# Gate and up of the second and third feed-forward as seven block products per chunk

## Chip, core and metric

One core of a Trainium2 chip runs one program: TensorE (PE in the rows), VectorE (DVE), ScalarE (ACT), GpSimd (POOL), and SyncE (SP), whose queue issues nearly all transfers. The metric is the device time of one execution in microseconds, the median of three runs.

## The reference, cut to what matters

Two two-layer transformer blocks of width 1024 on 256 tokens, in float32. Four sublayers are feed-forwards; the change concerns the one of the first block's second layer and the dense one of the second block:

```python
h = rms_norm(x, norm_ffn[i]) * (1.0 + sc2) + sh2
gt, up = jnp.split(h @ w_gate_up, 2, axis=-1)     # w_gate_up: 1024 x 5632
y = (jax.nn.silu(gt) * up) @ w_down               # w_down: 2816 x 1024
x = x + g2 * y
```

The shifts, scales and gates (sh2, sc2, g2 and others) are `cond @ ada_w + ada_b`, a 1024 x 6144 product per layer, called the modulation below. That of the next layer is worked out during a feed-forward.

## The kernel before

Activations lie with features on the 128 partitions and tokens along the columns: `xT` holds the residual, `hT` the normed input, each as 8 blocks of 128 features. Weights come in panels through a ring of four places of 4096 columns (2 MB each). SP issues them in the order of use; a panel waits until the panel four before it has been used (`panel_used`, `load` at L488). TensorE signals a panel as used with the first matmul that follows it (`mm`, L634 to L640).

**Second and third feed-forward before** (`ffn_scaled` on TensorE L853, VectorE L2022, ScalarE L3000). Gate and up are cut into eleven chunks, each with one panel of 256 gate and 256 up columns. In a chunk, TensorE works on two items of 128 gate and 128 up features: eight matmuls each, the weights loaded, 257 columns streamed. The input is `scaled_x`, the residual scaled by the gains but not yet by the tokens' root mean square; its 257th column is the shift. So TensorE need not wait for the norm. VectorE multiplies gate and up by `root_row`, ScalarE takes silu with the shift's part as bias, and VectorE makes the product (`gated_item`) into `act_t`. The first item also carries the norm's sums (`norm_sum` L718, `norm_spread` L734).

After each chunk follows one slice of the modulation. VectorE accumulates a panel of 512 columns in eight steps over the features (`ada_acc` L1881; the line of the steps in the rows is that of a helper, L1858, and L1895 for the first). TensorE sums over partitions in four small matmuls (`ada_sum` L704, waiting for `acc_ready`), and VectorE picks the columns out in three small operations (`ada` L1905). Chunks 1 to 10 run in a hardware loop; then eight down panels follow, 22 matmuls each.

**The first feed-forward** has 512 tokens, and its ten chunks are already block products (`block_products` L925): a 2 x 2 scheme with seven products in place of eight, sums of weight blocks (`blk_s`) and of token blocks, and results put together by VectorE. There VectorE makes the weight sums itself (`sum_blocks`). Its last six down panels use the scheme as well (`down_products` L889), and there GpSimd makes the weight sums, four additions of 128x1408 per pair of panels (L3536 to L3543).

The order of work is written out by hand: each engine has its own program, and semaphores join them. Helpers carry many rows' lines: `mm` L640, `turn` L649, `stt` L1858, `tt` L1861, ScalarE's `ac` L2927.

## Time and profile before

| | us |
|---|---|
| median of three runs | 2333.03 (2331.19 to 2333.99) |
| profiled execution | 2332.66 |
| its span | 2330.8 |
| TensorE busy | 2238.9 (96%) |
| VectorE busy | 1097.8 (47%) |
| ScalarE busy | 422.6 (18%) |
| GpSimd busy | 109.3 (5%) |

The span is the profiled execution from its first to its last recorded instruction, 1.9 us shorter than the execution's own time. Starts are counted from the span's start. A busy time in a merged row covers all its instructions. An instruction's time includes what it stood blocked after its start. The second feed-forward's chunks lie between about 1027 and 1187 us, the third's between about 1394 and 1555.

### The profile page before, as it was taken

The numbers are of one execution on the slowest core, as the hardware profiler recorded it, in microseconds if no ns is written. First come the engines' busy times: TensorE is split into PE (matmuls) and PEld (weight loads), VectorE is DVE, ScalarE is ACT, GpSimd is POOL, SyncE is SP. The second block draws the span as 40 slices with busy tenths as digits, with TensorE's granted clock in tenths as the row PEclk, the third lists the DMA queues.
The fourth block names the chain that finished last, engine by engine and source line by source line (L and its number), as shares of the span: only waits on it lengthen the run. The fifth ranks groups of instructions, "written<-read, shape, count | busy, mean of one in ns | idle before, by whom it ended". The sixth has DMA issues, their size and how long they took to land.

```text
span 2330.8 us, 39293 instructions
## 1 busy us (share of the span) xinstructions
PE 2238.9 (96%) x16782; PEld 1615.7 (69%) x16782; DVE 1097.8 (47%) x2189; ACT 422.6 (18%) x1013; POOL 109.3 (5%) x103
## 2 busy tenths in 40 slices
PE   6999999999999999899999999999998989999997
PEld 3444454478886887588888578888775866666665
DVE  3686464488886345846642656650434420000001
ACT  2311251100000012720000240000432311111101
POOL 0210210000001320000000000000012000000000
PEclk9999999999999999999999999999999989999999
DMA  9434522245445224048884427885441258888894
GB/s 325 173 123 156 169 69 73 72 146 199 161 148 157 75 76 151 1 139 291 291 241 143 145 90 248 290 269 168 156 157 61 80 183 316 324 324 324 324 337 170
DMA packets 306361, 428.14 MB, mean 184 GB/s; under 512 B 11747, under 2 KB 167010, under 8 KB 305946
## 3 DMA queue, kind: packets, MB, share of 16 engines
q1 hardware_dynamic: 303412, 422.55, 53.1%
q10 hardware_dynamic: 2790, 3.26, 0.4%
q8 instruction: 125, 2.05, 0.4%
q14 instruction: 34, 0.28, 0.0%
HBM read 424.55 MB, written 1.13 MB: 183 GB/s over the span
## 4 chain that ended last, share of the span: by engine, by line
PE 90%; DVE 5%; ACT 2%; issue 1%; SPq 1%; DMA 1%; DVEq 0%; ACTq 0%
PE banks L640 76%; PE banks L935 3%; ACT mem L2927 1%; PE banks L649 1%; DVE mem L1861 1%; PE banks L1655 1%; PE banks L1053 1%; DVE mem L1854 1%; PE banks L1486 1%; PE banks L1088 1%; DMA mem<-in_ada_w 1%; DVE mem L1858 1%; DVE mem L2470 1%; PE banks L1721 1%; PE banks L899 1%
## 5 line engine op out<-in xcount | busy, mean ns | idle before, releaser
L640 PE MATMUL banks<-mem 128*32 128x128 f32 (+7 forms) x12708 | 1821.3, 359 | 24.7 <-ACT mem L2927 8.8
L640 PEld LDWEIGHTS banks<-mem 128*128 128x128 f32 (+3 forms) x12708 | 1299.0, 148 | 519.2 <-issue 310.6
L1858 DVE SCALAR_TENSOR_TENSOR mem<-mem 128x512 f32<-128x512 f32 (+5 forms) x509 | 366.4, 745 | 14.1 <-ACT mem L2927 4.5
L2927 ACT ACTIVATE mem<-mem 128x256 f32<-128x256 f32 (+11 forms) x397 | 174.4, 490 | 655.0 <-DVE mem L1858 509.5
L1858 DVE SCALAR_TENSOR_TENSOR mem<-banks,mem 128x256 f32<-128x256 f32 (+7 forms) x258 | 133.4, 542 | 336.3 <-PE banks L640 223.5
L2927 ACT ACTIVATE mem<-banks 128x256 f32<-128x256 f32 (+8 forms) x345 | 132.7, 410 | 837.1 <-PE banks L640 534.8
L1861 DVE TENSOR_TENSOR mem<-mem,banks 128x256 f32<-128x256 f32 (+2 forms) x66 | 28.0, 425 | 424.6 <-ACT mem L2927 399.1
L1861 DVE TENSOR_TENSOR mem<-mem 128x256 f32<-128x256 f32 (+12 forms) x286 | 160.4, 571 | 38.6 <-ACT mem L2927 13.9
L1861 DVE TENSOR_TENSOR mem<-banks,mem 128x256 f32<-128x256 f32 (+4 forms) x274 | 111.6, 411 | 106.1 <-PE banks L640 63.7
L2927 ACT ACTIVATE mem<-banks,mem 128x256 f32<-128x256 f32 (+4 forms) x154 | 76.0, 500 | 383.2 <-DVE banks L1861 289.7
L649 PE MATMUL banks<-mem 128*128 128x128 f32 (+3 forms) x396 | 61.9, 294 | 28.7 <-DMA mem<-in_ctx 11.2
L649 PEld LDWEIGHTS banks<-mem 128*128 128x128 f32 (+3 forms) x396 | 46.5, 151 | 56.3 <-DVE mem L1854 21.9
L935 PE MATMUL banks<-mem 128*128 128x256 f32 x320 | 75.6, 379 | 0.0
L935 PEld LDWEIGHTS banks<-mem 128*128 128x128 f32 x320 | 60.8, 190 | 8.3
L1858 DVE SCALAR_TENSOR_TENSOR mem<-mem,banks 128x256 f32<-128x256 f32 (+1 forms) x108 | 47.2, 480 | 27.1 <-ACT mem L2927 22.4
L2927 ACT ACT_TABLE_LOAD x33 | 42.3, 1283 | 29.1 <-issue 28.6
L2033 DVE COPY mem<-banks 128x1 f32<-128x1 f32 x44 | 6.8, 155 | 83.1 <-PE banks L640 83.1
L3546 POOL MEMSET mem<- 128x2048 f32 x1 | 1.8, 1805 | 896.1 <-DVE mem L1858 896.1
L1861 DVE TENSOR_TENSOR banks<-banks,mem 128x256 f32<-128x256 f32 x76 | 31.4, 423 | 6.1 <-PE banks L1259 4.0
L1854 DVE TENSOR_SCALAR mem<-mem 128x256 f32<-128x256 f32 (+4 forms) x100 | 33.4, 368 | 2.0
L3536 POOL TENSOR_TENSOR mem<-mem 128x1408 f32<-128x1408 f32 x3 | 9.5, 3158 | 462.9 <-DMA mem<-in_ffn_w_out 419.2
L2428 DVE RECIPROCAL mem<-mem 128x512 f32<-128x512 f32 x6 | 20.1, 3353 | 22.6 <-ACT mem L2927 22.5
(188 smaller groups left out, 857.5 us busy)
## 6 DMA issues: line engine op xcount, KB each, us to landing
mem<-in_ada_w SPq DMA_DIRECT2D x96, 1024.0 KB, 10.8
mem<-in_moe_w_gate_up SPq DMA_DIRECT2D x64, 1024.0 KB, 12.9
mem<-in_ffn_w_in SPq DMA_DIRECT2D x44, 1024.0 KB, 6.9
mem<-in_moe_w_down SPq DMA_DIRECT2D x48, 768.0 KB, 9.5
mem<-in_moe_w_gate_up SPq DMA_DIRECT2D x32, 768.0 KB, 12.8
mem<-in_ffn_w_out SPq DMA_DIRECT2D x32, 704.0 KB, 6.9
mem<-in_ffn_w_gate_up SPq DMA_DIRECT2D x22, 1024.0 KB, 6.4
mem<-in_ab_w_in SPq DMA_DIRECT2D x16, 1024.0 KB, 7.8
```

The lines of the kernel that those rows point to most:

```text
L640: ins = nc.tensor.matmul(o, lhsT, rhs, start=start, stop=stop)
L649: return nc.tensor.transpose(o, i, ident[0:n, 0:n])
L899: last = nc.tensor.matmul(bank, lhs[:, k, :], rhs[:, k, :], start=False, stop=k == KE_FF - 1, skip_group_check=True)
L935: last = nc.tensor.matmul(bank, a[:, k, :], b[:, k, :], start=False, stop=k == 3, skip_group_check=True)
L1053: last = nc.tensor.matmul(PS[2 * (n % 2) + j][:, i * L:(i + 1) * L], qk[r, first + 4 + p, key * P:(key + 1) * P], qk[r, first + p, q:q + L ...
L1088: nc.tensor.matmul(bank[j * HD:(j + 1) * HD, off + os.start:off + os.stop], mv[:, key, h * HD:(h + 1) * HD], mix_weights(h, u, d)[:, ws], ...
L1486: return nc.tensor.matmul(bank[into, (m % 8) * width:(m % 8 + 1) * width], lhsT, rhs, start=True, stop=True)
L1655: last = nc.tensor.matmul(bank[:, b * 2 * CAP:(b + 1) * 2 * CAP], h_tok[:, t, k * P:(k + 1) * P], pick[:, t, :], start=t == 0, stop=t == 1)
L1854: return V.tensor_scalar(o, i, by, None, ALU.mult)
L1858: return V.scalar_tensor_tensor(out=o, in0=a, scalar=sc, in1=b, op0=op0, op1=op1)
L1861: return V.tensor_tensor(o, a, b, op)
L2927: ac = lambda o, i, f, **k: nc.scalar.activation(o, i, f, **k)
```

## The change

The first chunk stays in the old form. Chunks 1 to 10 of both stages get the block scheme of the first feed-forward, with three differences. The tokens (halves of 128) are the loaded operand, and 128 gate and 128 up columns are streamed together. The results have tokens on the partitions, so the product of silu and up is turned back, four 128x128 blocks per chunk (`turn_chunk`, one chunk late). And the weight sums are made by GpSimd (`column_sums`). The products need the normed and shifted input, so the first chunk also makes `hT`: VectorE multiplies `scaled_x` by `root_row`, ScalarE adds the shift (`shifted`), VectorE makes four token differences. The modulation's accumulation is cut into four pairs of steps with the combining additions between. The loops are written out. ScalarE also calls for the square root's table ahead of the norms' squares (`root_table`, also in other stages).

GpSimd, the weight sums:

```diff
+            def column_sums(stage):
+                pool.wait_ge(s["scaled"], 49 + 24 * stage)
+                for i in range(1, 11):
...
+                    pool.wait_ge(panel_loaded[u.panel % NSLOT], (u.panel // NSLOT + 1) * 32)
+                    if i > 2:
+                        pool.wait_ge(s["blk_ready"], u.ready - 5)
+                    G.tensor_tensor(u.made[0], paired(w, 1, 0), paired(w, 1, 1), ALU.add).then_inc(s["blk_sums"], 1)
+                    pool.wait_ge(s["blk_sums"], u.sums + 1)
+                    G.tensor_tensor(u.made[1], u.made[0], paired(w, 0, 0), ALU.subtract).then_inc(s["blk_sums"], 1)
+                    pool.wait_ge(s["blk_sums"], u.sums + 2)
+                    G.tensor_tensor(paired(w, 1, 0), paired(w, 0, 0), paired(w, 1, 0), ALU.subtract).then_inc(s["blk_sums"], 1)
+                    G.tensor_tensor(u.made[2], paired(w, 0, 1), u.made[1], ALU.subtract).then_inc(s["blk_sums"], 1)
```

TensorE, a chunk and the stage around it:

```diff
+                def chunk(i):
...
+                    product(a, tok_blocks(0, 0), paired(w, 0, 0)).then_inc(s["blk_act"], 1)
+                    pe.wait_ge(s["blk_sums"], u.sums + 2)
...
+                        pe.wait_ge(s["blk_taken"], u.taken - 7 + 4)
+                    product(b, tok_t2, u.made[1]).then_inc(s["blk_ready"], 1)
+                    product(cc, tok_t1, u.made[0]).then_inc(s["blk_ready"], 1)
+                    if i > 1:
+                        turn_chunk(i - 1)
+                    pe.wait_ge(s["blk_sums"], u.sums + 3)
...
+                    product(e, tok_t3, paired(w, 1, 0)).then_inc(s["blk_ready"], 1)
+                    pe.wait_ge(s["blk_copied"], u.first_copied)
+                    product(a, tok_blocks(1, 0), paired(w, 0, 1), more=True).then_inc(s["blk_act"], 1)
+                    pe.wait_ge(s["blk_sums"], u.sums + 4)
...
+                    product(d, tok_blocks(1, 1), u.made[2]).then_inc(s["blk_ready"], 1)
+                    pe.wait_ge(s["blk_taken"], u.taken + 3)
+                    product(e, tok_t4, paired(w, 1, 1), more=True).then_inc(s["blk_ready"], 1)
...
+                first_chunk()
+                ada_sum(nconds, blk_acc)
+                for i in range(1, 11):
+                    chunk(i)
+                    if i > 1:
+                        pe.wait_ge(s["blk_copied"], Turned(stage, i).last_copied)
+                    ada_sum(nconds, blk_acc)
```

VectorE, a chunk:

```diff
+                def chunk(i):
...
+                    ada(bias, 1 - par, i - 1, nconds)
...
+                    steps(0, 2)
+                    dve.wait_ge(s["blk_copied"], u.first_copied)
+                    dve.wait_ge(s["blk_ready"], u.ready + 1)
+                    made(1, tok_v, b, tok_m1)
+                    steps(2, 4)
+                    dve.wait_ge(s["blk_ready"], u.ready + 2)
+                    made(2, tok_w, cc, tok_v)
+                    steps(4, 6)
+                    dve.wait_ge(s["blk_ready"], u.ready + 3)
+                    made(3, tok_sum[:, 2, :], e, tok_w)
+                    steps(6, 8)
+                    dve.wait_ge(s["blk_silu"], u.silu + 1)
+                    made(4, tok_act[:, 0, :], tok_silu0, a[:, P:L], op=ALU.mult)
...
+                    made(5, tok_sum[:, 0, :], d, tok_w)
...
+                    made(6, tok_sum[:, 1, :], e, tok_v)
+                    dve.wait_ge(s["blk_silu"], u.silu + 2)
+                    made(7, tok_act[:, 1:4, :], tok_silu, tok_sum[:, :, P:L], op=ALU.mult)
```

VectorE, the first chunk:

```diff
+                def first_chunk():
...
+                    ada_acc(cond, nconds, blk_acc)
+                    root_inverted()
+                    row_copied()
+                    for k in range(KD):
+                        tt(hT[:, k, 0:L], scaled_x[:, k, 0:L], root_row).then_inc(s["scaled"], 1)
...
+                    scaled_item(0)
...
+                    scaled_item(1)
```

The same in the engines' orders. TensorE, one of chunks 1 to 10 of the second feed-forward, before (inside the loop) and now; L640 before and L668 now are `mm`, L677 is `turn`, L907 the second half of a product into the same bank:

```order
L859 REGISTER_ALU [waits panel_loaded3]
L640 MATMUL banks<-mem 128x257 [waits gu_taken]
L640 MATMUL banks<-mem 128x257 x15
L859 REGISTER_ALU
L640 MATMUL banks<-mem 128x257 [waits gu_taken]
L640 MATMUL banks<-mem 128x257 x15
L671 REGISTER_ALU
L711 REGISTER_ALU [waits acc_ready]
L640 MATMUL banks<-mem 32x128 [waits ada_taken]
L640 MATMUL banks<-mem 32x128 x3
```

```order
L668 MATMUL banks<-mem 128x256 [waits panel_loaded3]
L668 MATMUL banks<-mem 128x256 x3
L668 MATMUL banks<-mem 128x256 [waits blk_taken,blk_sums]
L668 MATMUL banks<-mem 128x256 x7
L677 MATMUL banks<-mem 128x128 [waits blk_taken]
L677 MATMUL banks<-mem 128x128 x3
L668 MATMUL banks<-mem 128x256 [waits blk_sums]
L668 MATMUL banks<-mem 128x256 x3
L907 MATMUL banks<-mem 128x256 [waits blk_copied]
...
L907 MATMUL banks<-mem 128x256 [waits blk_taken]
L907 MATMUL banks<-mem 128x256 x3
L668 MATMUL banks<-mem 32x128 [waits ada_taken,acc_ready,blk_copied]
```

Two items of 16 matmuls become seven products of four; the waits between them are new, on GpSimd's sums (`blk_sums`) and VectorE's additions (`blk_taken`), and four turns stand in the middle.

VectorE, one such chunk now, from the small operations on the last sums to the last product (L1950 are the steps of the modulation, L1953 `tt`):

```order
L1953 TENSOR_TENSOR mem<-banks,mem 128x128 [waits ada_ready]
L2005 TENSOR_REDUCE mem<-mem 128x4 [waits dve_step]
L1953 TENSOR_TENSOR mem<-mem 128x4 [waits dve_step]
L1964 TENSOR_SCALAR mem<-mem 128x512 [waits panel_loaded0]
L1950 SCALAR_TENSOR_TENSOR mem<-mem 128x512 [waits acc_step]
L1953 TENSOR_TENSOR mem<-banks,mem 128x256 [waits blk_taken,blk_ready,blk_copied]
L1950 SCALAR_TENSOR_TENSOR mem<-mem 128x512 [waits acc_step] x2
L1953 TENSOR_TENSOR mem<-banks,mem 128x256 [waits blk_taken,blk_ready]
...
L1953 TENSOR_TENSOR mem<-mem,banks 128x128 [waits blk_taken,blk_silu]
L1953 TENSOR_TENSOR mem<-banks,mem 128x256 [waits blk_taken,blk_ready] x2
L1953 TENSOR_TENSOR mem<-mem 128x3x128 [waits blk_taken,blk_silu]
```

The steps stood in one row of seven before; now they stand in pairs between additions that wait for TensorE. GpSimd, which had nothing in this stage, now, one chunk and the first row of the next:

```order
L3726 TENSOR_TENSOR mem<-mem 128x1024 [waits blk_ready,panel_loaded1]
L3728 TENSOR_TENSOR mem<-mem 128x1024 [waits blk_sums]
L3730 TENSOR_TENSOR mem<-mem 128x8x128 [waits blk_sums]
L3731 TENSOR_TENSOR mem<-mem 128x1024
L3726 TENSOR_TENSOR mem<-mem 128x1024 [waits blk_ready,panel_loaded3]
```

VectorE at the start of the stage, before and now:

```order
L1964 RECIPROCAL mem<-mem 128x2 [waits norm_rooted]
L1895 TENSOR_SCALAR mem<-mem 128x512 [waits panel_loaded0]
L1858 SCALAR_TENSOR_TENSOR mem<-mem 128x512 [waits acc_step] x7
L1970 COPY mem<-banks 128x256 [waits norm_spread,gu_ready]
L2033 COPY mem<-banks 128x1 [waits dve_step]
```

```order
L1987 TENSOR_SCALAR mem<-mem 128x512 [waits panel_loaded0]
L1950 SCALAR_TENSOR_TENSOR mem<-mem 128x512 [waits acc_step] x7
L2056 RECIPROCAL mem<-mem 128x2 [waits norm_rooted]
L2062 COPY mem<-banks 128x256 [waits norm_spread]
L1953 TENSOR_TENSOR mem<-mem 128x256 [waits dve_step]
L1953 TENSOR_TENSOR mem<-mem 128x256 x7
L2121 COPY mem<-banks 128x1 [waits gu_ready]
```

The first slice of the modulation moved ahead of the reciprocal, and eight scalings stand ahead of the first item.

## Rows read from the trace of the kernel before

**Rows 1.** The page, the chain that ended last, shares of the span by engine
```profile
PE 90%; DVE 5%; ACT 2%; issue 1%; SPq 1%; DMA 1%; DVEq 0%; ACTq 0%
```

**Rows 2.** Busy us by stretch: PE, PEld, DVE, ACT, POOL; PEclk, DMA share, GB/s
```profile
1080.00:1140.00 60.00, 60.00 (x300) 50.63 (x299) 36.92 (x81) 4.26 (x9) 0.00 (x0) 1.00 0.85 294
```

**Rows 3.** SP's timeline, second feed-forward: start, us, issue
```profile
1071.52 1.00 SPq L495 DMA_DIRECT2D mem<-in_ffn_w_in  x2
...
1085.99 1.00 SPq L495 DMA_DIRECT2D mem<-in_ffn_w_in  x2
```

**Rows 4.** TensorE's groups by shape: busy us, mean ns, idle before
```profile
L640 PE MATMUL banks<-mem 128*128 128x257 f32 x1504 | 334.3, 381 | 0.0
```

**Rows 5.** TensorE's timeline, first feed-forward, two block products
```profile
481.44 1.89 PE L640 MATMUL banks<-mem 128*128 128x256 f32 x8
483.17 1.89 PE L935 MATMUL banks<-mem 128*128 128x256 f32 x8
```

**Rows 6.** TensorE's timeline, attention: a group of turns and what follows
```profile
966.41 1.09 PE L649 MATMUL banks<-mem 128*128 128x128 f32 x8 [0.20 <-DVE mem L1854]
967.43 1.09 PE L1275 MATMUL banks<-mem 128*64 128x128 f32 x16
```

**Rows 7.** VectorE's timeline, second feed-forward, between two chunks
```profile
1043.60 0.28 DVE L1861 TENSOR_TENSOR mem<-banks,mem 128x128 f32<-128x128 f32 x1
...
1044.24 0.16 DVE L1861 TENSOR_TENSOR mem<-mem 128x4 f32<-128x4 f32 x1
1044.45 0.49 DVE L1895 TENSOR_SCALAR mem<-mem 128x512 f32<-128x512 f32 x1
1044.97 5.47 DVE L1858 SCALAR_TENSOR_TENSOR mem<-mem 128x512 f32<-128x512 f32 x7
```

**Rows 8.** GpSimd's timeline, down products of the first feed-forward
```profile
750.75 3.15 POOL L3536 TENSOR_TENSOR mem<-mem 128x1408 f32<-128x1408 f32 x1 [419.20 <-DMA mem<-in_ffn_w_out]
753.98 3.15 POOL L3538 TENSOR_TENSOR mem<-mem 128x1408 f32<-128x1408 f32 x1
...
787.65 3.16 POOL L3536 TENSOR_TENSOR mem<-mem 128x1408 f32<-128x1408 f32 x1 [24.17 <-DVE mem L1861]
...
794.18 3.22 POOL L3540 TENSOR_TENSOR mem<-mem 128x1408 f32<-128x1408 f32 x1
```

**Rows 9.** GpSimd's groups by shape
```profile
L3524 POOL TENSOR_TENSOR mem<-mem 128x256 f32<-128x256 f32 x32 | 22.6, 728 | 158.3 <-DMA mem<-mix_rows 158.2
```

**Rows 10.** VectorE's timeline beside the third and fourth row of rows 8
```profile
787.40 0.41 DVE L1861 TENSOR_TENSOR mem<-banks,mem 128x256 f32<-128x256 f32 x1
787.73 9.96 DVE L1858 SCALAR_TENSOR_TENSOR mem<-mem 128x256 f32<-128x256 f32 x3
```

**Rows 11.** VectorE's groups by shape
```profile
L1861 DVE TENSOR_TENSOR mem<-mem 128x256 f32<-128x256 f32 x83 | 35.0, 423 | 8.6 <-ACT mem L2927 5.8
```

**Rows 12.** One panel's two transfers, second feed-forward: issues, and time to landing
```profile
L495 SPq DMA_DIRECT2D mem<-in_ffn_w_in x2: 373/408/442, 1071.5 to 1072.1; - x2
...
DMA to landing us min/median/max: 5.2/6.4/7.6
```

**Rows 13.** Timelines at the second feed-forward's start, VectorE, then TensorE
```profile
1031.38 0.17 DVE L1964 RECIPROCAL mem<-mem 128x2 f32<-128x2 f32 x1 [4.19 <-ACT mem L2927]
...
1031.97 5.47 DVE L1858 SCALAR_TENSOR_TENSOR mem<-mem 128x512 f32<-128x512 f32 x7
...
1034.47 0.61 PE L738 MATMUL banks<-mem 128*128 128x128 f32 x4
```

**Rows 14.** TensorE's timeline, last chunk to down products
```profile
1188.69 11.61 PE L640 MATMUL banks<-mem 128*128 128x256 f32 x58 [1.56 <-DVE mem L1858]
```

**Rows 15.** ScalarE's timeline, norm behind the third feed-forward
```profile
1633.88 1.28 ACT L2927 ACT_TABLE_LOAD   x1
```

**Rows 16.** Busy us by stretch, as in rows 2
```profile
868.00:874.00 6.00, 4.79 (x15) 3.72 (x14) 5.15 (x13) 4.67 (x12) 0.00 (x0) 0.50 0.17 30
1188.00:1190.00 2.00, 1.31 (x6) 1.18 (x7) 1.52 (x5) 0.00 (x0) 0.00 (x0) 1.00 0.74 210
```

More of the change, by code:

```diff
@@ L379, in build, with __init__ @@
         gate_bias = work(15632, 2)
+        side = lambda k, n, first=0, end=L: act_t[:, k:k + n, L + first:L + end]
+        tok_blocks = lambda half, part: hT[:, 4 * half:4 * half + 4, part * P:part * P + P]
+        tok_t1, tok_t2, tok_t4 = side(0, 4, 0, P), side(0, 4, P), side(4, 4, 0, P)
+        tok_t3 = tok_blocks(0, 1)
+        tok_m1, tok_v, tok_w = (act_t[:, 8 + i, L:T2] for i in range(3))
+        tok_sum = side(11, 3)
+        tok_silu0, tok_silu = act_t[:, 14, L:L + P], side(15, 3, 0, P)
+        tok_act = side(18, 4, 0, P)
+        class Turned:
+            def __init__(self, stage, i):
+                self.p = 10 * stage + i - 1
+                self.tokens, self.sums, self.ready, self.silu = 4 + 4 * stage, 40 + 4 * self.p, 110 + 5 * self.p, 20 + 2 * self.p
+                self.taken = 120 + 7 * self.p
+                acts, copied = 30 + 30 * stage, 20 + 20 * stage
+                self.first_act = acts + (3 * i - 3 if i > 1 else 1)
+                self.last_turn, self.whole_act = acts + 3 * i - 2, acts + 3 * i - 1
+                self.first_copied = copied + (2 * i - 2 if i > 1 else 1)
+                self.last_copied = copied + 2 * i - 1
+                self.panel = FFN_FIRST[1 + stage] + 2 * i
+                self.banks = [PS[(6, 7, 0, 1, 2, 3)[(5 * (i - 1) + j + 2) % 6]][:, 0:L] for j in range(5)]
+                self.made = blk_s[i % 2]
+        turn_bank = lambda i: PS[4 + (i + TURN_BANK) % 2].rearrange("p (r n) -> p r n", r=2)
         class Blocks:
@@ L851, in ffn, with ffn_scaled @@
                         down_products(j)
-            def ffn_scaled(nconds):
-                def chunk(first=False):
+            def ffn_scaled(nconds, stage):
+                def first_chunk():
                     w = panel(8, 512)
@@ L869, in chunk, with product @@
                         last.then_inc(s["gu_ready"], 1)
-                        if opening:
+                        if item == 0:
                             norm_spread(L)
-                chunk(True)
-                ada_sum(nconds)
-                with turns(pe, 5, panels=(c["panels"], 4), ada=(c["ada"], 2), acc=(c["acc"], 2), gu=(c["gu"], 4)):
-                    for _ in range(2):
-                        chunk()
-                        ada_sum(nconds)
-                pe.wait_ge(s["gu_taken"], c["gu"].n + 2)
+                def product(bank, tokens, weights, more=False):
+                    o = bank.rearrange("p (q n) -> p q n", q=2)
+                    for k in range(4):
+                        if more:
+                            last = nc.tensor.matmul(o, tokens[:, k, :], weights[:, k], start=False, stop=k == 3, skip_group_check=True)
+                        else:
+                            last = mm(o, tokens[:, k, :], weights[:, k], k == 0, k == 3)
+                    return last
@@ new lines, in turn_chunk @@
+                def turn_chunk(i):
+                    u = Turned(stage, i)
+                    pe.wait_ge(s["blk_taken"], u.taken + 7)
+                    if i > 1:
+                        pe.wait_ge(s["blk_copied"], u.last_copied)
+                    assert c["ada"].place(2) != (i + TURN_BANK) % 2
+                    for r in range(2):
+                        for part in range(2):
+                            last = turn(turn_bank(i)[:, r, part * P:part * P + P], tok_act[:, 2 * r + part, :])
+                    last.then_inc(s["blk_act"], 1)
@@ L2042, in chunk @@
                     c["panels"].next()
-                    ada_acc(cond, nconds)
-                    for it in range(2):
-                        gated_item(i * 2 + it, first and it == 0)
-                    ada(bias, 1 - par, i, nconds)
-                chunk(0, True)
-                with turns(dve, 5, ada=(c["ada"], 2), gu=(c["gu"], 4), panels=(c["panels"], 4),
-                           astep=(c["astep"], 14 * nconds), step=(c["step"], 8)) as i:
-                    for j in range(2):
-                        chunk(i * 2 + (j + 1))
+                    ada_acc(cond, nconds, blk_acc)
@@ L2925, in _ @@
         def _(act):
-            c = {n: Count() for n in ("gu", "out", "proj", "mean", "scaled", "h", "fa", "exp", "max", "turn", "o", "tr", "pair", "step", "moved", "norms", "fixed")}
+            c = {n: Count() for n in ("gu", "out", "proj", "mean", "scaled", "h", "fa", "exp", "max", "turn", "o", "tr", "pair", "step", "moved", "norms", "fixed", "tables")}
             ac = lambda o, i, f, **k: nc.scalar.activation(o, i, f, **k)
@@ L2958, in norm_deferred, with shifted, root_table @@
                 c["scaled"].n += KD
+            def shifted(par, which):
+                for k in range(KD):
+                    await_("scaled", "scaled")
+                    v = hT[:, k, 0:L]
+                    ac(v, v, ACT.Identity, bias=mod[:, par, 24 * which + k, 0:1]).then_inc(s["h_ready"], 1)
+            def root_table():
+                n = c["tables"].next()
+                ac(rowvec[:, 48 + n:49 + n], norm_eps, ACT.Sqrt)
             def norm(par, which, parts, squared=False):
                 if not squared:
+                    if c["out"].n:
+                        root_table()
                     squares(parts * L, squares_t if which else hT)
```

134 lines of the change are left out of this document (103 added, 31 removed).

## The prediction

> **What bounds the kernel now.** Four views, in this order. First the page's chain of waits: 90% of the span lies on TensorE [rows 1], so only TensorE's own time, or a new wait of TensorE, can move the end. Second, the busy time by stretches: in the second feed-forward TensorE is busy 60.00 of 60 us at granted clock 1.00 while VectorE is busy 36.92 and GpSimd 0 [rows 2]. DMA is busy 0.85 of the time. Third, the issues on SP's queue, which mark the end of each chunk: 1071.52 to 1085.99, so a chunk lasts **14.47 us** [rows 3]. Fourth, VectorE's and GpSimd's timelines, in this stage and where the two last ran together (the down products of the first feed-forward), since the change sends new work to both.
>
> **TensorE's chunk.** Each matmul is two instructions in the records. 1504 of the 257-wide kind took 334.3 us, 0.222 each [rows 4]; 64 of them are 14.2 us, and 0.27 is left for the modulation sums. The new chunk has seven block products of four matmuls. The same shape, eight instructions, follows itself every 1.73 us in the first feed-forward [rows 5], so 7 x 1.73 = 12.11. Four turns of 128x128 are added: in the attention such a group of eight instructions holds the engine 1.02 us [rows 6]. With the sums, 12.11 + 1.02 + 0.27 = **13.40 us**, 1.07 less than 14.47. That is all the change can give: 10 chunks x 2 stages x 1.07 = 21 us. Loading tokens in place of weights costs nothing: the loads keep their number and shape beside the products. DMA still has time: it was busy 0.85 of 14.47 us, 12.3, under 13.40 [rows 2, 3].
>
> **VectorE and GpSimd in a chunk.** GpSimd gets four additions of 128x1024. Its 1408-wide ones take 3.15 us and follow each other every 3.23 [rows 8]; 256-wide ones take 0.728 [rows 9]. Between them 1024 is 0.728 + 768 x (3.15 - 0.728) / 1152 = 2.34, with the gap 2.42, four 9.7. VectorE keeps its eight modulation steps (0.49 + 5.47, [rows 7]) and the three small operations behind the sums (1043.60 to 1044.45, 0.85). It loses two gated items and gets six operations on PSUM (one is 128 wide), about 0.41 each [rows 10], 2.4 us, and one of 384 columns on SBUF, about 0.6. Alone that is 9.8 us of 13.40, and would fit. ScalarE gets four short operations per chunk in place of two; they run beside products, and only the last one (384 columns) stands in VectorE's chain, some 0.5 us before its last product. SP issues the same transfers in the same order, each when TensorE has left a place.
>
> They are not alone. The decisive rows are 787.65 to 797.40: GpSimd runs three additions from SBUF, and VectorE's three 256-wide operations with two SBUF inputs take 9.96 us together [rows 8, 10], where one of that size takes 0.423 [rows 11]. Each waited until GpSimd's current addition had ended, and then one passed. The operation on PSUM beside GpSimd's start kept its 0.41 [rows 10]. GpSimd lost little: three additions took 9.75 us with the three in between, 3.23 + 3.23 + 3.15 = 9.61 alone, 0.05 for each.
>
> Ten of VectorE's operations in a new chunk are of the kind that waits: the eight steps (the first, of one input, I count with them), the 384-wide product and one small addition, 0.49 + 5.47 + 0.6 + 0.16 = 6.7 us. While GpSimd works, one passes per addition. A 512-wide step takes 5.47 / 7 = 0.78 us [rows 7], 0.36 more than a 256-wide one, so about 0.4 for GpSimd. So a train of four additions takes 9.7 + 3 x 0.4 = 10.9 us and lets four steps (3.1 us) by; 6.7 - 3.1 = 3.6 us must lie outside it. That gives **14.5 us**, if all else VectorE does (2.4 on PSUM, 0.7 small) hides beside GpSimd, and **17.6** if none does. Below both, at 14.0, lies the case in which only the columns count (four of 2.34, seven steps of about 0.53, 0.9 for the rest). I take the middle, **16.0**: VectorE works in order, and its PSUM operations wait for products that come at TensorE's pace, half of them when no addition runs.
>
> TensorE cannot stay at 13.40 then: each chunk ends with the modulation sums, which wait for the eighth step, and the chunk's last product waits for VectorE's third addition from PSUM, which has six steps ahead of it. Both stand behind steps that wait for GpSimd, and behind the sums on TensorE's queue stands the whole next chunk; the place of the weight panel comes free with the sums' first matmul, so the next panel, and with it GpSimd's next train, shifts by the same time.
>
> By the Trainium skill, SBUF: State Buffer, section Who interferes with whom, a VectorE operation with two SBUF inputs and a GpSimd operation that reads SBUF exclude each other for the whole instruction. The waits of [rows 10] agree; the 0.05 us that GpSimd lost per operation does not, since a whole 0.42 was due. With whole instructions the chunk would be 9.7 + 6.7 = 16.4, and the forecast about 8 us higher.
>
> Are the sums themselves late? The panel pair lands 0.5 + 7.6 us after its issue [rows 12]; two additions later, at 8.1 + 4.8 + 0.8 = 13.7, the first made weights stand, and TensorE wants them one product into the next chunk, at 13.4 + 1.73 = 15.1. No wait, with 1.4 us to spare.
>
> **Start and end of a stage.** The first chunk keeps its products, but VectorE's order changes: eight steps come ahead of the reciprocal. VectorE is free 4.19 us before 1031.38 [rows 13]; the steps (6 us) put the reciprocal near 1033.3, and GpSimd's first train, whose panel is loaded ahead of the stage, holds scale, addition and a step back by one of its additions or a little more, some 2 to 3 us: 1036. TensorE asks at 1034.47 [rows 13], so it waits 1.9. Then eight scalings (0.42 each), four token differences of 512 columns (0.8 each) and two items with a table load between them come before the first chunk's second product; I put its wait at 2.1. Together **+4**, between 0 (all covered) and +6. At the end the wait of 1.56 us before the down products [rows 14] goes, and one turn (1.02) comes: **-0.5**. The tenth chunk has no train behind it: -1.1. The square root tables loaded ahead save at most 1.28 us [rows 15] once, mostly hidden: 0.
>
> **Sum.** Per stage 9 x (16.0 - 14.47) = +13.8, -1.1, +4, -0.5: +16.2. Two stages: **+32 us**. The profiled execution took 2332.66, 0.37 under the median of the three runs, 2333.03; 2333 + 32 = **2365 us**. With 14.5 per chunk it is +5, with 17.6 +61: 2338 to 2394 is this case's own range.
>
> **Rivals.**
> 1. *The two engines hardly meet.* If VectorE finds its steps done when the train begins, TensorE keeps 13.40: 2 x (-10.7 + 4 - 0.5) = -14, **2319 us**; with the start covered too, 2311. For it: 9.8 us of VectorE's work, and GpSimd waits for the panel until 8 us into a chunk. Against it: a train of 9.7 us or more reaches over the chunk's end into the next one's steps, whatever its phase. It decides below 14.2 us per chunk (9 x (T - 14.47) + 2.4 = 0). Chance 0.24.
> 2. *It comes out even*, near 14.2 to 14.5 us a chunk, close to the bound of columns alone: **2333**. Chance 0.09.
> 3. *The waits cool TensorE.* After broken work around 866 the granted clock was 0.50, the 1.2 GHz level, from 868 to 874, while the wait of 1.56 at 1188 left it at 1.00 [rows 14, 16]. If waits of over 3 us in every second chunk cost a fall like this, each takes about 3.5 us: 10 of them, +35 on the forecast, **2400 us**. Chance 0.07.
> The forecast itself has 0.60.
>
> **How the numbers follow.** About 0.2% (4.7 us) is what a measurement of this kernel can tell from no change. Slower: forecast and rival 3, less the forecast's lowest edge, given to no change: 0.65. Same: 0.11. Faster: 0.24. The range leaves out some 1 in 10 at each end: 2315, inside rival 1, to 2394.
>
> **What would show it.** Right: GpSimd busy some 100 us per stage; VectorE's 128x512 steps well over their 0.78 us, many near 2 to 3; TensorE idle in front of the modulation sums and of each chunk's last product, released by VectorE; SP's issues 15 to 17 us apart, perhaps long and short by turns. Wrong: issues 13.4 apart and steps still at 0.8 (rival 1); granted clock at 0.50 inside the stage (rival 3); TensorE waiting for GpSimd's sums themselves, which I cost at nothing; block products that do not follow each other every 1.73 us, which would break the floor.

## The result, and the profile after

| | before | after |
|---|---|---|
| median of the runs shown, us | 2333.39 (4 runs, 2331.19 to 2333.99) | 2374.41 (4 runs, 2360.87 to 2381.35) |
| ratio, with its 95% interval | | 1.017 [1.015, 1.019] |
| span of the profiled execution, us | 2330.8 | 2379.6 |
| mean granted clock of TensorE | 0.982 | 0.968 |

The kernel is 41 us slower. The forecast was 2365, in a range from 2315 to 2394. The execution that the profile shows is the slowest of the four, 2381.35 us, 7 above the median.

Read the views in the prediction's order. The chain of waits of the changed kernel, which answers to [rows 1]:

```profile
PE 83%; DVE 10%; issue 3%; ACT 2%; SPq 1%; DMA 1%; DVEq 0%; ACTq 0%
```

TensorE has lost seven points, and VectorE and "issue" have them. The stretch of [rows 2] (us, then busy time of PE, PEld, DVE, ACT, POOL, then PEclk, DMA share, GB/s), its last two thirds, and ten us out of them:

```profile
1080.00:1140.00 60.00, 48.11 (x221) 38.87 (x222) 52.00 (x64) 6.04 (x14) 32.14 (x13) 0.87 0.65 224
1100.00:1140.00 40.00, 29.81 (x124) 23.28 (x123) 34.57 (x39) 3.35 (x8) 21.75 (x9) 0.81 0.59 203
1111.00:1121.00 10.00, 7.37 (x25) 5.14 (x24) 7.18 (x11) 0.91 (x2) 3.27 (x2) 0.50 0.42 136
```

TensorE was busy all 60 us before; now it is idle for 12, and in part of what is left its granted clock is at 0.50, the 1.2 GHz level. VectorE is busy 52 us instead of 37. That is not work alone: the first experiment below gives VectorE the same program, gets through more chunks in this stretch, and has it busy 40.0. The rest holds waits. The ends of the chunks, on SP's queue (start, us, issue), which answer to [rows 3]:

```profile
1082.27 1.00 SPq L523 DMA_DIRECT2D mem<-in_ffn_w_in  x2
...
1095.37 1.00 SPq L523 DMA_DIRECT2D mem<-in_ffn_w_in  x2
...
1115.71 1.00 SPq L523 DMA_DIRECT2D mem<-in_ffn_w_in  x2
...
1136.22 1.00 SPq L523 DMA_DIRECT2D mem<-in_ffn_w_in  x2
```

The chunks last 13.10, 20.34 and 20.51 us. From the end of chunk 0 (1048.49) to that of chunk 9 (1199.83) the mean is 16.8; in the third feed-forward (1441.65 to 1592.83) it is 16.8 too. Before, a chunk took 14.3 to 14.5.

What is the shape of one long chunk? GpSimd's timeline first (start, us, instruction, idle before), its four additions for one chunk, called the train:

```profile
1103.64 2.38 POOL L3726 TENSOR_TENSOR mem<-mem 128x1024 f32<-128x1024 f32 x1 [2.82 <-DMA mem<-in_ffn_w_in]
1106.10 2.67 POOL L3728 TENSOR_TENSOR mem<-mem 128x1024 f32<-128x1024 f32 x1
1108.84 2.68 POOL L3730 TENSOR_TENSOR mem<-mem 128x1024 f32<-128x1024 f32 x1
1111.48 2.79 POOL L3731 TENSOR_TENSOR mem<-mem 128x1024 f32<-128x1024 f32 x1
```

VectorE's timeline beside it:

```profile
1102.28 1.53 DVE L1950 SCALAR_TENSOR_TENSOR mem<-mem 128x512 f32<-128x512 f32 x2
1103.72 0.42 DVE L1953 TENSOR_TENSOR mem<-banks,mem 128x256 f32<-128x256 f32 x1
1104.06 5.25 DVE L1950 SCALAR_TENSOR_TENSOR mem<-mem 128x512 f32<-128x512 f32 x2
1109.23 0.41 DVE L1953 TENSOR_TENSOR mem<-banks,mem 128x256 f32<-128x256 f32 x1
1109.57 5.24 DVE L1950 SCALAR_TENSOR_TENSOR mem<-mem 128x512 f32<-128x512 f32 x2
```

Two steps take 1.53 us ahead of the train and 5.25 in it. The additions on PSUM between them, beside a running GpSimd, keep their 0.41. And TensorE:

```profile
1100.41 0.60 PE L677 MATMUL banks<-mem 128*128 128x128 f32 x4
1100.85 1.89 PE L668 MATMUL banks<-mem 128*128 128x256 f32 x8
1102.58 1.89 PE L907 MATMUL banks<-mem 128*128 128x256 f32 x8
1104.31 1.89 PE L668 MATMUL banks<-mem 128*128 128x256 f32 x8
1109.70 2.59 PE L907 MATMUL banks<-mem 128*128 128x256 f32 x8 [3.50 <-DVE mem L1953]
1114.91 8.83 PE L668 MATMUL banks<-mem 128*32 128x128 f32 x32 [2.63 <-issue]
```

The chunk's last product starts at 1109.70, just after VectorE's third addition from PSUM (1109.23 + 0.41). The modulation sums start at 1114.91, just after the eighth step (1109.57 + 5.24 = 1114.81). The profile calls the second wait "issue", but that end shows what it waited for. After the two waits, 32 instructions take 8.83 us; the same 32 take 5.80 at 1094.78. That is the clock, 0.50 from 1111 to 1121.

So the loss splits. The two chunks that end at 1136.22 took 40.85 us. The undisturbed pace, measured below, is 13.08, so 14.7 is lost: 10.2 in TensorE's four waits there (3.50, 2.63 and, in the next chunk, 0.85 and 3.21), and the rest, 4.5, by an estimate from these rows, in running at the lower clock.

### The profile page after: what moved, and what is told of

It is laid out like the page before. It is cut to its first block, busy times and chain, and to the rows that moved or that the text cites. A ratio compares the mean times of both kernels' runs of the same rounds, so it can differ in the third digit from the quotient of the medians.

```text
span 2379.6 us, 38904 instructions
## 1 busy us (share of the span) xinstructions
PE 2245.0 (94%) x16702; PEld 1614.5 (68%) x16702; DVE 1223.2 (51%) x2193; ACT 447.0 (19%) x1076; POOL 316.3 (13%) x183
## 3 DMA queue, kind: packets, MB, share of 16 engines
HBM read 424.55 MB, written 1.13 MB: 179 GB/s over the span
## 4 chain that ended last, share of the span: by engine, by line
PE 83%; DVE 10%; issue 3%; ACT 2%; SPq 1%; DMA 1%; DVEq 0%; ACTq 0%
PE banks L668 67%; PE banks L1027 3%; DVE mem L1950 3%; DVE mem L1953 3%; PE banks L907 3%; ACT mem L3061 2%; PE banks L677 1%; PE banks L1747 1%; DVE mem L1946 1%; PE banks L1145 1%; PE banks L1180 1%; DMA mem<-in_ada_w 1%; PE banks L1578 1%; DVE mem L2604 1%; PE banks L1813 1%
## 5 line engine op out<-in xcount | busy, mean ns | idle before, releaser
L668 PE MATMUL banks<-mem 128*32 128x128 f32 (+5 forms) x12228 | 1744.4, 360 | 45.9 <-issue 25.7
L668 PEld LDWEIGHTS banks<-mem 128*32 128x32 f32 (+3 forms) x12228 | 1221.5, 148 | 532.8 <-issue 342.7
L1950 DVE SCALAR_TENSOR_TENSOR mem<-mem 128x512 f32<-128x512 f32 (+5 forms) x509 | 450.6, 910 | 11.9 <-ACT mem L3061 4.5
L1950 DVE SCALAR_TENSOR_TENSOR mem<-banks,mem 128x256 f32<-128x256 f32 (+7 forms) x258 | 133.4, 542 | 335.1 <-PE banks L668 219.8
L1953 DVE TENSOR_TENSOR mem<-mem,banks 128x256 f32<-128x256 f32 (+3 forms) x86 | 33.5, 391 | 423.4 <-ACT mem L3061 398.6
L1953 DVE TENSOR_TENSOR mem<-mem 128x256 f32<-128x256 f32 (+9 forms) x330 | 206.0, 637 | 46.2 <-ACT mem L3061 25.7
L1953 DVE TENSOR_TENSOR mem<-banks,mem 128x256 f32<-128x256 f32 (+3 forms) x334 | 137.4, 413 | 134.1 <-PE banks L668 82.0
L3726 POOL TENSOR_TENSOR mem<-mem 128x1024 f32<-128x1024 f32 x20 | 49.8, 2492 | 550.5 <-DMA mem<-in_ffn_w_gate_up 290.5
L677 PE MATMUL banks<-mem 128*128 128x128 f32 (+4 forms) x476 | 75.3, 294 | 28.6 <-DMA mem<-in_ctx 11.3
L907 PE MATMUL banks<-mem 128*128 128x256 f32 x320 | 81.0, 398 | 18.8 <-DVE mem L1953 18.8
L677 PEld LDWEIGHTS banks<-mem 128*128 128x128 f32 (+4 forms) x476 | 57.6, 151 | 57.4 <-issue 21.8
L907 PEld LDWEIGHTS banks<-mem 128*128 128x128 f32 x320 | 62.7, 198 | 30.4 <-DVE mem L1953 21.6
L1027 PE MATMUL banks<-mem 128*128 128x256 f32 x320 | 75.6, 379 | 0.0
L1027 PEld LDWEIGHTS banks<-mem 128*128 128x128 f32 x320 | 60.8, 190 | 8.3
L3728 POOL TENSOR_TENSOR mem<-mem 128x1024 f32<-128x1024 f32 x20 | 52.9, 2645 | 1.6
L3731 POOL TENSOR_TENSOR mem<-mem 128x1024 f32<-128x1024 f32 x20 | 53.0, 2648 | 0.0
L3730 POOL TENSOR_TENSOR mem<-mem 128x1024 f32<-128x1024 f32 x20 | 52.0, 2602 | 1.6
## 6 DMA issues: line engine op xcount, KB each, us to landing
mem<-in_ada_w SPq DMA_DIRECT2D x96, 1024.0 KB, 10.9
```

What stands on the lines that cost most here:

```text
L668: ins = nc.tensor.matmul(o, lhsT, rhs, start=start, stop=stop)
L677: return nc.tensor.transpose(o, i, ident[0:n, 0:n])
L907: last = nc.tensor.matmul(o, tokens[:, k, :], weights[:, k], start=False, stop=k == 3, skip_group_check=True)
L1027: last = nc.tensor.matmul(bank, a[:, k, :], b[:, k, :], start=False, stop=k == 3, skip_group_check=True)
L1950: return V.scalar_tensor_tensor(out=o, in0=a, scalar=sc, in1=b, op0=op0, op1=op1)
L1953: return V.tensor_tensor(o, a, b, op)
```

## The experiments

Four theories were put to the chip. **A**, the forecast's: a VectorE instruction whose operands are all in SBUF stands still while GpSimd adds; TensorE then waits for VectorE. **B**: VectorE's order of work is too long for a chunk, with or without GpSimd. **C**: TensorE waits for the weight sums themselves. **D**: the clock that falls after waits is the main loss.

### GpSimd's additions cut to 8 columns

```diff
+            cut = lambda v: v[:, 0:1, 0:1, 0:8]
...
-                    G.tensor_tensor(u.made[0], paired(w, 1, 0), paired(w, 1, 1), ALU.add)
+                    G.tensor_tensor(cut(u.made[0]), cut(paired(w, 1, 0)), cut(paired(w, 1, 1)), ALU.add)
```

and the other three likewise. The sums of all other columns are left out.

> GpSimd's four additions of a chunk are cut to 8 columns each; the sums of the weights are left out (the rest is as in the changed kernel). Theory A (VectorE's instructions that read and write SBUF stand still while GpSimd adds): the steps take their undisturbed 0.6 us, chunks fall from 16.8 to 13.1 to 13.5 us, and both stages give back 9 x 3.5 us: 2374 - 63 = about 2311 us, faster than the kernel before. Theory B (VectorE's order of steps and combinations is too long for a chunk, with or without GpSimd): chunks stay at 16 us or more, 2365 to 2374. Theory C (TensorE waits for the weight sums themselves): 2311 as with A; the run with the accumulator in PSUM tells A from C. Theory D (the clock's fall after waits is the main loss): the waits that cool it go too, 2311 or below, and the granted clock is back at 0.98.

Measured: 2305.11 us, ratio to the kernel before 0.9876 [0.9859, 0.9892], granted clock 0.981. SP's queue:

```profile
1071.56 1.00 SPq L523 DMA_DIRECT2D mem<-in_ffn_w_in  x2
...
1084.64 1.00 SPq L523 DMA_DIRECT2D mem<-in_ffn_w_in  x2
...
1097.72 1.00 SPq L523 DMA_DIRECT2D mem<-in_ffn_w_in  x2
```

13.08 a chunk from chunk 2 on (12.92 for one of them): TensorE's own pace. Chunk 1 alone takes longer, 16.62, for a wait at the start of the stage that comes up again below. VectorE's program is unchanged and fits, so B falls. A, C and D stand.

### The steps' running sum in PSUM

```diff
+                        of = acc[:, j, :] if mid is None else mid
                         if k == 0:
-                            last = V.tensor_scalar(acc[:, j, :], w[:, 0, :], cc, None, ALU.mult)
+                            last = V.tensor_scalar(of, w[:, 0, :], cc, None, ALU.mult)
                         else:
-                            last = stt(acc[:, j, :], w[:, k, :], cc, acc[:, j, :])
+                            last = stt(acc[:, j, :] if k == 7 else of, w[:, k, :], cc, of)
```

with `mid` the bank that the next chunk's first product takes. TensorE's order keeps them apart: the modulation sums, which wait for the eighth step, stand ahead of that product.

> The eight modulation steps of chunks 1 to 10 keep their running sum in the product bank that stands idle in that chunk, and only the last step writes SBUF: each step then reads one operand from SBUF and one from PSUM. GpSimd's additions are unchanged. Theory A: a step that has only one SBUF operand doesn't wait for GpSimd; what still waits is the product of silu with the sums (2.7 us) and small additions (1.7): chunks of 13.5 to 14.5 us, 2374 - 2 x 9 x 2.8 = about 2323 us (2310 to 2335). Theory B: the steps cost the same or more from PSUM, 2374 or above. Theory C: the sums end when they did, 2374.

Measured: 2309.38 us, ratio 0.9895 [0.9877, 0.9913], clock 0.982. GpSimd has its full work here, and TensorE is never idle in the stretch that was worst (columns as above):

```profile
1100.00:1140.00 40.00, 40.00 (x215) 33.73 (x211) 35.44 (x55) 5.67 (x13) 29.78 (x14) 1.00 0.93 318
```

VectorE's timeline in one chunk:

```profile
1082.94 1.54 DVE L1950 SCALAR_TENSOR_TENSOR banks<-mem,banks 128x512 f32<-128x512 f32 x2
...
1085.50 0.75 DVE L1950 SCALAR_TENSOR_TENSOR mem<-mem,banks 128x512 f32<-128x512 f32 x1
...
1088.09 2.08 DVE L1953 TENSOR_TENSOR mem<-mem 128x384 f32<-128x384 f32 x1 [0.59 <-ACT mem L3062]
...
1090.72 1.68 DVE L1953 TENSOR_TENSOR mem<-mem 128x4 f32<-128x4 f32 x1
```

GpSimd adds from 1082.53 to 1092.38. The steps, with one operand in SBUF, keep 0.75 to 0.77 each beside it. The two operations whose operands both lie in SBUF still stand, even one of four columns (1.68 us; 0.16 in [rows 7]), but no wait of TensorE is near them. C falls: GpSimd still makes all the sums, 9.85 us for a train here and 10.63 there, and the time is gone. A holds, and the chunk is back at 13.08, shorter than the expectation allowed; the time lies just under its 2310.

### The start of a stage

In the first chunk the eight steps were cut into 0 to 2, 3 to 6 and 7, with the reciprocal and the copy of the spread row between them:

```diff
-                    c["panels"].next()
-                    ada_acc(cond, nconds, blk_acc)
...
+                    ada_steps(cond, nconds, blk_acc, 0, 3)
                     root_inverted()
+                    ada_steps(cond, nconds, blk_acc, 3, 7)
                     row_copied()
+                    ada_steps(cond, nconds, blk_acc, 7, 8)
```

> In the first chunk of a stage the reciprocal and the copy of the spread row are placed between the modulation steps instead of behind all eight; nothing else. All theories: TensorE's wait for the spread (2.35 us in stage 2, 2.7 in stage 3) goes, at most 2 x 2.5 us: 2369 us, a change that three rounds hardly show. If the reciprocal is late for another reason (the square root before it), nothing: 2374.

Measured: 2377.67 us (2365.85 to 2384.10), ratio 1.0197 [1.0174, 1.0219]: nothing to be told from the changed kernel. TensorE's waits at that start (waiter, releaser, us in total, times, longest), two of four rows of the changed kernel, from 1028 to 1230:

```profile
PE banks L766 <- DVE mem L2056: 2.4, 1, 2.4
PE banks L668 <- DVE mem L1950: 0.4, 1, 0.4
```

then the first of three of this one, from 1020 to 1060:

```profile
PE banks L668 <- DVE mem L1950: 2.2, 1, 2.2
```

The wait for the spread goes, as expected: chunk 0 takes 15.70 us from the stage's modulation panel (1027.59) to its end (1043.29), as it did before the change, instead of 19.99. But the next wait, for the gated item ahead of chunk 1's second product, grows from 0.4 to 2.2, the trains meet the steps in another order, and chunk 1 takes 20.59 us instead of 13.25. A wait that goes in front of others may buy nothing.

### The sums on VectorE

The four additions stand in VectorE's order at three places near a chunk's end, and GpSimd does none of them:

```diff
                     made(4, tok_act[:, 0, :], tok_silu0, a[:, P:L], op=ALU.mult)
...
+                    sum_cols(i + 1, 0)
...
                     made(6, tok_sum[:, 1, :], e, tok_v)
+                    sum_cols(i + 1, 1)
...
                     made(7, tok_act[:, 1:4, :], tok_silu, tok_sum[:, :, P:L], op=ALU.mult)
+                    sum_cols(i + 1, 2)
+                    sum_cols(i + 1, 3)
```

> The four additions of a chunk's weights run on VectorE between its steps instead of on GpSimd; GpSimd is idle in both stages. Theory A: nothing waits for GpSimd, but VectorE has 9.8 + 4 x 1.2 = 14.7 us of work in a chunk and becomes the bound: 14.7 to 15.5 a chunk, 2374 - 2 x 9 x 1.7 = about 2343 us (2330 to 2360). Theory B (too much work on VectorE already): half as much again makes it clearly slower, 2400 or more. Theory C: sums that come later than GpSimd's would make it slower as well.

Measured: 2314.99 us, ratio 0.9919 [0.9902, 0.9935]; chunks of 13.08 to 13.3 from chunk 2 on. VectorE's group of such additions over the run (count, busy us, mean ns, idle before; 80 of the 124 are the moved ones), and its timeline in one chunk:

```profile
L1953 DVE TENSOR_TENSOR mem<-mem 128x1024 f32<-128x1024 f32 x124 | 149.3, 1219 | 15.9 <-DMA mem<-in_ffn_w_in 12.7 <-PE banks L668 2.3 <-ACT mem L3088 0.7
...
1097.52 1.22 DVE L1953 TENSOR_TENSOR mem<-mem 128x1024 f32<-128x1024 f32 x1
1098.65 0.95 DVE L1953 TENSOR_TENSOR mem<-banks,mem 128x256 f32<-128x256 f32 x2
1099.52 3.95 DVE L1953 TENSOR_TENSOR mem<-mem 128x1024 f32<-128x1024 f32 x4
```

The price was right, 1.22 us for an addition. (The row of four holds the other three and the 384-wide product between them.) What was put too high is VectorE's own work. It is busy 58.57 of 60 us (1080 to 1140), so a chunk of 13.3 is about all it can do. An addition starts 1.13 us before what follows it, and four of them are 4.5 us, so the rest is 8.8, not the forecast's 9.8. The first experiment agrees: 40.0 us busy in 60, at 13.08 a chunk, is 8.7. The same additions cost less on VectorE than beside it on GpSimd.

### Half of the columns, and the same work in shorter instructions

Half of each addition left out, by the first experiment's edit with another cut:

```diff
-            cut = lambda v: v[:, 0:1, 0:1, 0:8]
+            cut = lambda v: v[:, 0:2]
```

> GpSimd's four additions of a chunk go over half of the columns (512 of 1024; half of the weight sums are left out). Theory A, with the waiting as long as the addition that is met: an addition takes about 1.2 us, the train about 5 us instead of 10.9, and VectorE's steps stand half as long; TensorE has about 2 us of slack by the run with the accumulator in PSUM (two waits of 2.5 and 1.7 us cost nothing there), so chunks fall to 13.1 to 14 us: 2305 to 2325 us. If each meeting costs the same whatever the length of the addition (a fixed price of changing hands): near 2374.

Measured: 2303.05 us, ratio 0.9872 [0.9855, 0.9888], 13.08 a chunk behind chunk 1. VectorE's 128x512 steps mean 785 ns over the run, against 942 in the changed kernel and 755 before. But this run has half the work too, so shorter additions of the full work were tried, four of 256 columns and then two of 512 in place of one:

```diff
+                def in_parts(o, x, y, op):
+                    for q in range(4):
+                        last = G.tensor_tensor(o[:, q:q + 1], x[:, q:q + 1], y[:, q:q + 1], op)
+                    return last
...
-                    G.tensor_tensor(u.made[0], paired(w, 1, 0), paired(w, 1, 1), ALU.add).then_inc(s["blk_sums"], 1)
+                    in_parts(u.made[0], paired(w, 1, 0), paired(w, 1, 1), ALU.add).then_inc(s["blk_sums"], 1)
```

> Each of GpSimd's four additions is cut into four of 256 columns (0.73 us each by the row of before), the same work in shorter instructions. Theory A, with a waiting step let in at the end of the running addition: a step waits at most 0.75 us instead of 2.5, but up to sixteen additions can each be met, so all eight steps and the small operations meet one: chunk of 14 to 16 us, 2325 to 2360. If GpSimd keeps the way until its queue pauses: a step would stand for the whole train, 11 us, and the time would rise to 2400 or more. If the number of meetings sets the price: 2400 as well.

Measured, four parts: 2338.71 us, ratio 1.0021 [1.0012, 1.0031]; most chunks take 14.84. VectorE's timeline, a pair of steps in the midst of additions, and GpSimd's:

```profile
1092.20 2.02 DVE L1950 SCALAR_TENSOR_TENSOR mem<-mem 128x512 f32<-128x512 f32 x2
```

```profile
1089.09 36.50 POOL L3721 TENSOR_TENSOR mem<-mem 128x256 f32<-128x256 f32 x38
```

A pair of steps now takes 2.02 us, not 5.25. But 38 additions without a pause take 36.50, 0.96 each where [rows 9] have 0.728. One by one in the trace they are of two kinds, 1.17 us where a step meets them and 0.72 where none does. Sixteen take some 15 us, as long as the chunk, and GpSimd has become the bound: TensorE's waits from 1042 to 1189 hold

```profile
PE banks L668 <- POOL mem L3721: 9.9, 16, 0.9
```

This is theory C come true, by the edit that eases A. Two parts of 512 columns:

```diff
-                    for q in range(4):
-                        last = G.tensor_tensor(o[:, q:q + 1], x[:, q:q + 1], y[:, q:q + 1], op)
+                    for q in (0, 2):
+                        last = G.tensor_tensor(o[:, q:q + 2], x[:, q:q + 2], y[:, q:q + 2], op)
```

> Each of GpSimd's four additions is cut into two of 512 columns, the full sums. The run with half of the columns showed such additions at 1.33 to 1.45 us and VectorE's steps nearly undisturbed (785 ns against 755). If the length of one addition decides how long a step stands: train 8 x 1.4 = 11.2 us, below TensorE's 13.08, chunks of 13.1 to 13.6 and 2305 to 2320 us, from a change on GpSimd's side alone. If it was the halved amount of work that helped: steps wait as in the changed kernel, chunks of 15 us or more, 2340 to 2375.

Measured: 2339.38 us, ratio 1.0027 [1.0017, 1.0038], between the two expectations and just under the second: a miss of the first. The train takes 11.83 us (eight additions without a pause from 1098.96), and pairs of steps in it 2.5 to 3.2 us; chunks alternate between 13 or 14 and 16. In the run with half of the columns a train was only 5.7 us (1092.45 to 1098.15) and met one pair of steps (2.42 us at 1092.03); so, as these traces read, it was fast because half of the work was gone, not because its instructions were short. Cutting GpSimd's work finer, in either of these two ways, gets back 35 us of the 41.

### Which operands make a step stand

The running sum goes back and forth between SBUF and PSUM:

```diff
+                        of = acc[:, j, :] if mid is None else mid
...
+                        elif k % 2:
+                            last = stt(acc[:, j, :] if k == 7 else of, w[:, k, :], cc, acc[:, j, :])
                         else:
-                            last = stt(acc[:, j, :], w[:, k, :], cc, acc[:, j, :])
+                            last = stt(acc[:, j, :], w[:, k, :], cc, of)
```

> In chunks 1 to 10 the running sum goes back and forth: steps 1, 3, 5 read two SBUF operands and write PSUM, steps 2, 4, 6 read one from SBUF and one from PSUM and write SBUF, steps 0 and 7 as in the changed kernel. GpSimd's additions are whole. If two operands read from SBUF are what makes a step stand: the odd steps wait and the even ones keep 0.75 us; about half of the waits, chunks of 14 to 15.5 us, 2325 to 2350. If a write to SBUF is what makes it stand: the even steps wait and the odd ones don't, the same time. If both are needed: hardly any wait, 2310.

Measured: 2334.99 us, ratio 1.0004 [0.9995, 1.0013], as expected for half of the waits. VectorE's groups (count, busy us, mean ns, idle before), the odd steps and then the even ones:

```profile
L1950 DVE SCALAR_TENSOR_TENSOR banks<-mem 128x512 f32<-128x512 f32 x60 | 63.3, 1055 | 2.1
L1950 DVE SCALAR_TENSOR_TENSOR mem<-mem,banks 128x512 f32<-128x512 f32 x60 | 44.2, 737 | 0.0
```

The steps that read two SBUF operands wait (1055 ns on the mean, 1.75 us for the one at 1112.10 that meets an addition) though they write PSUM; those that read one don't, though they write SBUF. It is the reading of two. The first step, of one input from SBUF to SBUF, stands too: 2.66 us at 1105.85 in this run, 0.48 alone. With its output in PSUM, in the run of the second experiment, it takes 0.74 and doesn't stand, also where it lies within an addition.

The Trainium skill, SBUF — State Buffer, section Who interferes with whom, has just these classes: two SBUF inputs contend with a GpSimd instruction that reads, and so does a scaling by a scalar from SBUF to SBUF in its fast mode, while other operations with one SBUF input do not. These two runs agree. On the same page, section SBUF: two separate sides, the Trainium skill says that whichever engine comes second blocks for the whole instruction. With 256-column additions that is not what is seen: 16 x 0.728 + 7 x 0.755 + 0.48 = 17.4 us would be due for them and the steps alone, and the chunk took 14.84; an addition that a step meets grows by 0.45 us, not by the step's 0.755. What part of the two instructions overlaps, these runs don't show.

### A version that beats both

First the two that still stood were freed: ScalarE writes its silu of three blocks into the bank that the last addition has just read, and VectorE's small sum goes to the modulation's own bank.

```diff
-                link(V.tensor_reduce(ada_cols[:, 0:m], own, X, ALU.add))
...
+                link(V.tensor_reduce(summed[:, 0:m], own, X, ALU.add))
...
-                    ac(tok_silu, tok_sum[:, :, 0:P], ACT.Silu).then_inc(s["blk_silu"], 1)
+                    ac(u.silus, tok_sum[:, :, 0:P], ACT.Silu).then_inc(s["blk_silu"], 1)
```

> As the run with the accumulator in PSUM, and ScalarE's silu of three blocks and the small sum of the modulation go to PSUM too, so that no operation of VectorE in chunks 1 to 10 reads two SBUF operands. Theory A: the waits of 2.5 and 1.7 us that were left in a chunk go, but they lay beside TensorE's work: 13.08 a chunk as before, 2307 to 2309 us, no difference to the run without them. If they still held TensorE somewhere: up to 2 us a stage less.

Measured: 2309.98 us, ratio 0.9904 [0.9887, 0.9921]: no difference, as expected, since those waits lay beside TensorE's work. Then the first chunk as well, its steps in PSUM and the reciprocal and the copy between them:

```diff
-                    c["panels"].next()
-                    ada_acc(cond, nconds, blk_acc)
...
+                    ada_steps(cond, nconds, blk_acc, 0, 3, PS[7])
                     root_inverted()
+                    ada_steps(cond, nconds, blk_acc, 3, 7, PS[7])
                     row_copied()
+                    ada_steps(cond, nconds, blk_acc, 7, 8, PS[7])
```

> All of the run before it, and the first chunk of a stage too: steps with the sum in PSUM, the reciprocal and the copy of the spread row between them. By the first run without additions, chunk 0 ends 2.7 us earlier than with only chunks 1 to 10 changed (1041.86 against 1044.54 us): 2309 - 2 x 2.7 = about 2304 us (2300 to 2308).

Measured: 2306.39 us, ratio 0.9891 [0.9874, 0.9907], 27 us under the kernel before; the interval overlaps that of the run before it. Chunk 0 ends at 1041.45 and chunk 9 at 1162.86, against 1046.98 and 1164.95; but this execution also came to the stage 1.4 us earlier (its modulation panel is issued at 1025.76, not 1027.18). Counted from there, chunk 0 is 4.1 us shorter and chunk 1 3.7 longer (16.93 against 13.25), with a wait of 2.25 us and the clock at 0.50 behind it. So 0.7 us is left of the start's edit here, and 0.9 in the third feed-forward: the loss has moved into chunk 1, as in the run above that changed the start alone. Nearly all that this version gains comes from the sum in PSUM. GpSimd's group of additions, one of four, has a mean that nothing disturbs:

```profile
L3736 POOL TENSOR_TENSOR mem<-mem 128x1024 f32<-128x1024 f32 x20 | 47.2, 2358 | 1.6
```

## Why the prediction held, and where its sizes were off

**The mechanism was right and shown.** Without the additions, with the same additions on VectorE, or with one operand moved out of SBUF, the loss is gone; the spots where TensorE waits are the two that the prediction named, the modulation sums and the chunk's last product.

**The floor, 13.40.** It is 13.08. The products follow each other every 1.73 us as taken from [rows 5]. The turns were mis-sized: four instructions and 0.43 us (1100.41 to 1100.85), not the group of eight and 1.02 of [rows 6]; 0.54 is left for the sums, not 0.27. So the change could give more than the 21 us that were put as its most.

**The train, 10.9.** It took 10.63 (1103.64 to 1114.27) and let four steps by, as said. How it is made up was off: an addition alone takes 2.36, and a passing step costs GpSimd 0.3 to 0.4 (2.67 to 2.79), not the 0.05 read from [rows 8, 10], and near the 0.4 that the sum put in.

**The chunk, 16.0.** It is 16.8, within its bounds of 14.5 and 17.6, in an execution 7 us slower than the median; if all of that lay in the 18 chunks, they would last 16.4 in the median one, by this estimate. That 16.0 came so near is in part luck: it is the middle between two bounds 3 us apart, VectorE's 9.8 of work in it was 1 us too much, and a term was left out, the clock. TensorE's waits in the second feed-forward are 14.3 us at the modulation sums and 8.3 at the last products; nine chunks lose 9 x (16.8 - 13.08) = 33.5. The rest of some 11 us is lower clock: the granted clock was 0.50 in four stretches of 23 us together (1076.9 to 1080.1, 1111.0 to 1121.1, 1134.9 to 1141.5, 1182.7 to 1185.9), in which TensorE was busy 19.8, and half of that, 9.9, is lost. That is rival 3's mechanism, as a part of the forecast's case and at a third of the loss. Theory D is wrong as the main cause; the clock follows the waits, and returns to 0.98 once they are gone. The mean also hides chunks from 13 to 21 us: a train that falls on the steps makes a long chunk, and that delays the release of the panel's place, and with it the next load and the next train.

**The start, +4.** Chunk 0 ends 4.3 us later in the second feed-forward (its distance to before grows from 1.62 to 5.91) and 4.6 in the third. The sum held, its parts did not: the spread cost 2.35 and 2.7 where 1.9 was put (the forecast's own times, 1036 and 1034.47, give 1.5), and the clock at 0.50 behind that wait (1039.3 to 1042.6, and likewise in the third) some 1.7, which was not put at all. The second product's wait, put at 2.1, lies in chunk 1 and was 0.4 and 0.6; in the runs whose start has no wait for the spread it is 2.1 to 2.2.

**The end.** The tenth chunk was to give 1.1, having no train behind it. In the second feed-forward it cost 0.3 (14.74 against 14.47): TensorE waited for nothing in it, but the clock fell to 0.50 after the ninth chunk's last wait (2.46 us, until 1199.42), and the modulation sums at its start took 7.44 us where 5.80 is usual. In the third it gave 1.4 (13.11 against 14.48). The way into the down panels gave 1.2 in each stage where 0.5 was put: the wait of 1.56 went, as forecast, and the turn takes 0.43, not 1.02.

**The sum.** Per stage +16.2 was forecast; from the stage's modulation panel to the first panel of the next part, the profiled execution shows 24.6 and 23.1, of which the chunks carry 7.5 and 7.3 more than their 13.8. Behind the third feed-forward 1.1 came back, where the forecast put 0: the norm's table load of [rows 15] has gone out of its chain. Another 1.6 us lay ahead of the second feed-forward; executions with the same code up to there come to it anywhere from 1024.3 to 1028.5, so a single profile can't tell this from chance.

**The sums late, at nothing.** Right for this kernel: no wait of TensorE names GpSimd. With the additions cut into four it was 9.9 us.

**The rivals.** That the two engines hardly meet (2319) did not come in this kernel. In the one with the sum in PSUM their meetings no longer reach TensorE, and that gave even more, by the shorter floor. The even outcome did not come.

## What to carry to other kernels

Work given to GpSimd is not free for VectorE: before you put element-wise work there, list which VectorE operations in the same stretch read two SBUF operands (or scale from SBUF to SBUF), and follow who waits for them. If a PSUM bank stands idle, keep a running sum there: five changed lines turned a loss of 41 us into a gain of 24. Look at short instructions too, since a four-column addition stood 1.7 us, and price the alternative, as VectorE did the same additions in 1.22 us each against GpSimd's 2.36.

## What was not expected of the hardware

- Short GpSimd additions and VectorE steps run in part side by side: beside 256-column additions a step takes about 1.0 us for 0.755, and the addition that it meets 1.17 for 0.72. Beside 1024-column ones a step takes some 2.6, and the addition 2.67 to 2.79 for 2.36.
- Behind TensorE's wait of 3.50 us that ended at 1109.70, the granted clock was 0.50, the 1.2 GHz level, from 1111 to 1121; two waits in each chunk, of 0.9 us or less, in the run with four parts, left it at 1.00 from 1100 to 1140.
- Four turns of 128x128 between block products hold TensorE 0.43 us.
